# Reordering the head of a decoder layer: x in four pieces, its norm weights first, the identity first, half of the squares later

### Which function is being tuned?

```python
u = rms_norm(x, attn_norm_w)                       # mean of squares over the 2048 columns
z, xbc, dt, q, k, v, gates = split(u @ w_in)       # 2048 x 16960
y_ssm  = ssd(conv(xbc), softplus(dt), ...) @ w_ssm_out
y_attn = sliding_window_attention(q, k, v) @ w_attn_out
h = x + (sigmoid(g_ssm) * y_ssm + sigmoid(g_attn) * y_attn) @ w_o
h = h + (gelu(conv(gate)) * val) @ w_ffn_out       # gate, val = rms_norm(h) @ w_ffn_in
out = rms_norm(h, final_norm_w)
```

### What does the change do?

x comes in four column pieces of 512 instead of two of 1024. Order of the transfers before: x half 0, all parameters, weights 0, x half 1, weights 1. After: x piece 0, the 16 norm columns of the parameters, weights 0, x pieces 1 and 2, weights 1, x piece 3, the other parameter columns. GpSimd makes the identity first, with a semaphore of its own. The fillers go from 9 and 14 to 13 and 18. ScalarE and VectorE do the first weight unit after two normalised tiles instead of four, and ScalarE squares the first half of x after the fourth weight unit instead of after the first. The clearing of `rstd` goes away.

```diff
@@ -211,10 +211,10 @@
         hi_ready, lo_ready, unit_used = sem("hi_ready"), sem("lo_ready"), sem("unit_used")
         pair_free = {A: sem("pair_a_free"), B: sem("pair_b_free")}
 
-        x_landed = [[sem(f"x_landed{t}{j}") for j in range(2)] for t in range(TT)]
+        x_landed = [sem(f"x_landed{j}") for j in range(4)]
         h1_landed = [sem(f"h1_landed{t}") for t in range(TT)]
-        par_landed, fw_landed = sem("par_landed"), sem("fw_landed")
-        consts_ready, squares_done = sem("consts_ready"), sem("squares_done")
+        norm_landed, par_landed, fw_landed = sem("norm_landed"), sem("par_landed"), sem("fw_landed")
+        ident_ready, consts_ready, squares_done = sem("ident_ready"), sem("consts_ready"), sem("squares_done")
         mean_ready, rstd_ready = sem("mean_ready"), sem("rstd_ready")
         panel_added, rb_ready, rt_turned = sem("panel_added"), sem("rb_ready"), sem("rt_turned")
         norm_turned, uh_ready, u_ready = sem("norm_turned"), sem("uh_ready"), sem("u_ready")
@@ -257,8 +257,8 @@
         def _(sp):
             def load_x(j):
                 for t in range(TT):
-                    c = slice(j * (D // 2), (j + 1) * (D // 2))
-                    sp.dma_start(x_tok[:, t, c], x_v[t][:, c]).then_inc(x_landed[t][j], 16)
+                    c = slice(j * W5, (j + 1) * W5)
+                    sp.dma_start(x_tok[:, t, c], x_v[t][:, c]).then_inc(x_landed[j], 16)
 
             def load(s, d, src, kt, w):
 
@@ -278,12 +278,14 @@
                 for i in range(k // 2):
                     stream(s + i, d, name, 2 * i, 2, c, W5)
 
-            for i in range(2):
-
-                load_x(i)
-                if i == 0:
-                    sp.dma_start(par[:], params).then_inc(par_landed, 16)
-                stream(U_DT + i, 0, "in", 8 * i, 8, C_DT, P)
+            load_x(0)
+            sp.dma_start(par[:, 0:KD], params[:, 0:KD]).then_inc(norm_landed, 16)
+            stream(U_DT, 0, "in", 0, 8, C_DT, P)
+            load_x(1)
+            load_x(2)
+            stream(U_DT + 1, 0, "in", 8, 8, C_DT, P)
+            load_x(3)
+            sp.dma_start(par[:, KD:PW], params[:, KD:PW]).then_inc(par_landed, 16)
             rows(U_KV, 0, "in", C_K, KD)
             def group(g, d):
                 for i in range(4):
@@ -351,9 +353,12 @@
 
         @block.gpsimd
         def _(po):
+            po.memset(ident[:], 0.0)
+            po.drain()
+            po.affine_select(out=ident[:], in_=ident[:], compare_op=ALU.not_equal, fill=1.0,
+                             base=0, pattern=[[-1, P]], channel_multiplier=1).then_inc(ident_ready, 1)
             po.memset(neghalf[:], -0.5)
             po.memset(inv_w[:], 1.0 / GW)
-            po.memset(ident[:], 0.0)
             po.memset(masks[:], 1.0)
             po.memset(strict[:], 1.0)
             for h in range(AH):
@@ -362,10 +367,6 @@
             po.iota(disti[:, 0:P], [[-1, P]], base=0, channel_multiplier=1)
             po.iota(disti[:, P:3 * P], [[-1, 2 * P]], base=P, channel_multiplier=1)
             po.drain()
-            po.affine_select(out=ident[:], in_=ident[:], compare_op=ALU.not_equal, fill=1.0,
-                             base=0, pattern=[[-1, P]], channel_multiplier=1)
-            po.drain()
-            po.memset(rstd[:], 0.0).then_inc(consts_ready, 1)
 
             for i in (0, 2):
                 po.affine_select(out=masks[:, i, :], in_=masks[:, i, :], compare_op=ALU.is_ge, fill=0.0,
@@ -443,27 +444,29 @@
 
             def x_squares(j):
 
+                for i in range(2):
+                    act.wait_ge(x_landed[2 * j + i], 16 * TT)
                 for t in range(TT):
-                    act.wait_ge(x_landed[t][j], 16)
                     act.drain()
                     last = act.activation(xsq[:], x_tok[:, t, j * (D // 2):(j + 1) * (D // 2)], ACT.Square,
                                           accum_out=ss[:, t, j:j + 1])
                 return last
 
-            def norm_hi(name, base, panel):
-
-                for k in range(4 * panel, 4 * panel + 4):
+            def norm_hi(name, base, panel, part=slice(0, 4)):
+
+                for k in range(4 * panel, 4 * panel + 4)[part]:
                     act.wait_ge(norm_turned, base + k + 1)
                     act.activation(uHL[:, k, 0, :], ps[:, M + k % 4, 0:SEQ], ACT.Identity,
                                    scale=pcol(name, k)).then_inc(uh_ready, 1)
 
 
-            norm_hi("attn_norm", 0, 0)
+            norm_hi("attn_norm", 0, 0, slice(0, 2))
             hi_of(0, 0)
-            x_squares(0)
+            norm_hi("attn_norm", 0, 0, slice(2, 4))
             for i in range(1, 4):
                 norm_hi("attn_norm", 0, i)
                 hi_of(i, 0)
+            x_squares(0)
             hi_of(4, 0)
             x_squares(1).then_inc(squares_done, 1)
             hi_of(5, 0)
@@ -473,6 +476,7 @@
                 hi_of(u, 0)
 
             act.wait_ge(dt_abs, 1)
+            act.wait_ge(par_landed, 16)
             act.activation(dtw[:, 1, :], dtw[:, 1, :], ACT.Exp, scale=-1.0)
             act.activation(dtw[:, 7, 0:1], par[0:SH, PC["a_log"]:PC["a_log"] + 1], ACT.Exp).then_inc(dt_exp, 1)
             for u in range(8, 10):
@@ -853,15 +857,18 @@
                 ve.drain()
                 ve.tensor_scalar(ssum[:, t0:t1], ssum[:, t0:t1], 1.0 / D, EPS, ALU.mult, ALU.add).then_inc(mean_ready, 1)
 
-            def norm_lo(name, base, panel):
-                for k in range(4 * panel, 4 * panel + 4):
+            def norm_lo(name, base, panel, part=slice(0, 4)):
+                for k in range(4 * panel, 4 * panel + 4)[part]:
                     ve.wait_ge(uh_ready, base + k + 1)
                     ve.scalar_tensor_tensor(out=uHL[:, k, 1, :], in0=ps[:, M + k % 4, 0:SEQ], scalar=pcol(name, k),
                                             in1=uHL[:, k, 0, :].bitcast(F32), op0=ALU.mult,
                                             op1=ALU.subtract).then_inc(u_ready, 1)
 
 
-            for i in range(4):
+            norm_lo("attn_norm", 0, 0, slice(0, 2))
+            lo_of(0, 0)
+            norm_lo("attn_norm", 0, 0, slice(2, 4))
+            for i in range(1, 4):
                 norm_lo("attn_norm", 0, i)
                 lo_of(i, 0)
             lo_of(4, 0)
@@ -899,6 +906,7 @@
 
             W = lambda i: dtw[:, i, :]
             ve.wait_ge(half_kept, 1)
+            ve.wait_ge(par_landed, 16)
             ve.tensor_tensor(W(0), ps[0:SH, A, 0:SEQ], hb[0:SH, 0], ALU.add).then_inc(pair_free[A], 1)
             ve.drain()
             ve.tensor_tensor(W(0), W(0), rt[0:SH, :], ALU.mult)
@@ -940,7 +948,7 @@
 
             atanh_start()
             lo_of(9, 0)
-            ve.wait_ge(consts_ready, 2)
+            ve.wait_ge(consts_ready, 1)
 
             def dt_side(u):
                 if u == 0:
@@ -1408,11 +1416,10 @@
 
             def turn_first(k):
                 if k < KD:
-                    if k % (KD // 2) == 0:
-                        for t in range(TT):
-                            pe.wait_ge(x_landed[t][k // (KD // 2)], 16)
+                    if k % 4 == 0:
+                        pe.wait_ge(x_landed[k // 4], 16 * TT)
                     if k == 0:
-                        pe.wait_ge(par_landed, 16)
+                        pe.wait_ge(norm_landed, 16)
                     turn_norm(x_tok, 0, k)
 
             def turn_rstd(n):
@@ -1428,11 +1435,11 @@
                 for _ in range(n):
                     pe.transpose(ps[:, B, 0:P], ident[:], ident[:])
 
-            pe.wait_ge(consts_ready, 1)
-            keep_busy(9)
+            pe.wait_ge(ident_ready, 1)
+            keep_busy(13)
             for k in range(4):
                 turn_first(k)
-            keep_busy(14)
+            keep_busy(18)
 
             for i in range(2):
                 columns(U_DT + i, 0, A, KD, 8 * i, 8, w=P, before=lambda kk: pe.wait_ge(u_ready, kk + 1),
```

### What did one profiled run look like?

One profiled execution on the slowest core, in us unless ns is written; L12 is line 12 of the kernel. 1 busy time (PEld: TensorE's weight loads), 2 busy tenths in 40 slices (PEclk: granted clock), 3 DMA queues, 4 the chain that ended last, 5 costly groups with the idle time before them and its releaser, 6 DMA issues.

```text
span 1938.9 us, 28968 instructions
## 1 busy us (share of the span) xinstructions
PE 1921.0 (99%) x10273; PEld 1634.6 (84%) x10273; DVE 1265.0 (65%) x1534; ACT 1084.6 (56%) x1474; POOL 33.5 (2%) x80
## 2 busy tenths in 40 slices
PE   8999999999999999999999999999999999999998
PEld 7888888888887878888888888888888888888886
DVE  6777788777868975544454555776776666744454
ACT  6567756676556764444344445666666666534443
POOL 1000000000000100000000000000000000000000
PEclk9999999999999999999999999999999999999999
DMA  7766676666654437666666565666666656665564
GB/s 222 209 186 173 196 205 176 192 174 204 197 154 135 133 122 217 193 188 196 195 193 195 175 228 195 197 187 186 191 189 194 187 184 187 192 200 192 194 195 141
DMA packets 294134, 362.05 MB, mean 187 GB/s; under 512 B 10864, under 2 KB 217776, under 8 KB 292656
## 3 DMA queue, kind: packets, MB, share of 16 engines
q1 hardware_dynamic: 294064, 361.12, 61.0%
HBM read 358.91 MB, written 2.16 MB: 186 GB/s over the span
## 4 chain that ended last, share of the span: by engine, by line
PE 97%; DVE 1%; ACT 1%; issue 0%; DMA 0%; DVEq 0%; SPq 0%; POOLq 0%; POOL 0%; ACTq 0%
PE ps L1373 35%; PE ps L1375 18%; PE ps L1358 13%; PE ps L1359 13%; PE ps L1360 13%; PE ps L1561 1%; PE ps L1489 1%; PE ps L1502 1%; PE ps L1513 0%; PE ps L1562 0%; PE ps L1550 0%; PE ps L1406 0%; DMA par<-params 0%; DVE lo L847 0%; ACT hi L437 0%
## 5 line engine op out<-in xcount | busy, mean ns | idle before, releaser
L847 DVE TENSOR_TENSOR lo<-raw,hi 128x1024 fp32r<-128x1024 f32 x658 | 801.6, 1224 | 520.7 <-ACT hi L437 515.1
L1373 PE MATMUL ps<-uHL,hi 128*128 128x512 f32 x2960 | 1042.3, 396 | 1.3 <-DVE uHL L859 1.0
L437 ACT ACTIVATE hi<-raw 128x1024 fp32r<-128x1024 f32 x658 | 688.9, 1055 | 519.3 <-PE ps L1360 386.0
L1375 PE MATMUL ps<-uHL,lo 128*128 128x256 f32 x2960 | 829.1, 280 | 0.0
L1373 PEld LDWEIGHTS ps<-uHL,hi 128*128 128x128 f32 x2960 | 554.9, 187 | 131.7 <-issue 5.0
L1375 PEld LDWEIGHTS ps<-uHL,lo 128*128 128x128 f32 x2960 | 559.9, 189 | 0.1
L1360 PE MATMUL ps<-hi,aL 128*128 128x512 f32 x384 | 149.6, 390 | 0.0
L1360 PE MATMUL ps<-hi,hL 128*128 128x512 f32 x352 | 137.0, 389 | 0.0
L1359 PE MATMUL ps<-lo,hH 128*128 128x512 f32 x352 | 137.0, 389 | 0.0
L1358 PE MATMUL ps<-hi,hH 128*128 128x512 f32 x352 | 137.0, 389 | 0.0
L442 ACT ACTIVATE hb<-ps 128x512 f32<-128x512 f32 x92 | 54.7, 595 | 124.1 <-PE ps L1375 124.1
(11 more groups left out here) (190 smaller groups left out, 1644.8 us busy)
## 6 DMA issues: line engine op xcount, KB each, us to landing
raw<-w_in SPq DMA_DIRECT2D x266, 512.0 KB, 4.3
raw<-w_ffn_in SPq DMA_DIRECT2D x176, 512.0 KB, 3.7
raw<-w_ffn_out SPq DMA_DIRECT2D x88, 512.0 KB, 4.3
raw<-w_ssm_out SPq DMA_DIRECT2D x64, 512.0 KB, 4.3
raw<-w_attn_out SPq DMA_DIRECT2D x32, 512.0 KB, 4.3
raw<-w_o SPq DMA_DIRECT2D x32, 512.0 KB, 4.3
rows_b<-cum_rows SPq DMA_DIRECT2D x8, 1024.0 KB, 6.6
x_tok<-x SPq DMA_DIRECT2D x4, 512.0 KB, 6.8
```

The source lines that it names most:

```text
L437: act.activation(hi[:, s % SLOTS, :], raw[:, s % SLOTS, :], ACT.Copy).then_inc(hi_ready, 1)
L847: ve.tensor_tensor(lo[:, s % SLOTS, :], raw[:, s % SLOTS, :], hi[:, s % SLOTS, :].bitcast(F32), ALU.subtract).then_inc(lo_ready, 1)
L1373: pe.matmul(ps[:, pair + c, :], w_hi, uHL[:, kk].rearrange("p a n -> p (a n)"), start=kk == 0, stop=False)
L1375: last = pe.matmul(ps[:, pair + c, 0:SEQ], w_lo, uHL[:, kk, 0, :], start=False, stop=kk == k - 1)
```

### How long did it take before?

| | |
|---|---|
| three runs | 1941.22 us median (1940.36 to 1941.28) |
| profiled execution | 1941.04 us; span in the profile 1938.9 us |
| TensorE busy | 1921.0 us, 99% |
| VectorE, ScalarE, GpSimd busy | 65%, 56%, 2% |
| granted TensorE clock | 0.999 |
| DMA | 362.05 MB, 187 GB/s mean |
| chain that ended last | TensorE 97%, VectorE 1%, ScalarE 1% |

### Did it help?

New time over old: 0.9987, so close to no change.

| | before | after |
|---|---|---|
| median of 22 runs | 1940.72 us (1940.34 to 1941.35) | 1938.20 us (1937.75 to 1938.91) |
| ratio | | 0.9987, interval 0.9981 to 0.9992 |
| profiled execution, its span | 1941.04 us, 1938.9 us | 1938.91 us, 1937.2 us |
| TensorE busy | 1921.0 us | 1922.5 us |

The kernel became 2.5 us, or 0.13%, faster, where 1.6 us was forecast. Note that the profiled execution after is the longest of its 22, 0.7 us above the median. This turns out to matter.

A forecast was written before the change was run, and what follows sets the result against it. TensorE was taken as the bound, busy without a gap from 22.8 us on; its first projection matmul moves from 12.68 to about 11.1 us, so 1941.2 - 1.6 = 1939.6 us, range 1938.3 to 1941.1.

The forecast's parts named there:

- the order of the transfers: Head: 512 KB of x and 8 KB of parameters first, landing at about 5.3 us in place of 7.62.
- The feared late landing of the small rows of parameters: Head, case for a slower end: parameters land only at 7.6 us, four extra fillers cost 0.85 us, 1942.1 us.
- 18 fillers at 0.214 us: After the first transposes end at 7.25 us: fillers take 3.84 us, so the first projection matmul comes at about 11.1 us.
- The term of -0.85 us for four more fillers: Before the first projection: 18 fillers in place of 14 take 0.85 us more than before.
- the weights' path: Before the first projection: landing, two normalised tiles, high part 1.06 us, low part 1.23 us; ready near 9.4 us, ahead of filler.
- the 6.8 us forecast: Head: landing of the first weights at about 6.8 us, by the same count of data moved.
- the first round: Start of the projection: no term of its own; after the first matmul the chain was said to keep its pitch.
- squares: Moved behind the fourth weight unit: end near 27 us, before the row of scales is wanted at about 30 us.
- busy without a gap from 22.8 us on: TensorE after the head: no gap from 22.8 us on, so the 1.6 us gained should reach the end.
- its starting point: Time of the kernel before, 1941.2 us, from which the 1.6 us gain was subtracted.

### Why was the prediction right in direction and short by 0.9 us?

**The cause of the gain, as forecast: the order of the transfers.** The forecast was that the first piece of x (512 KB) and 8 KB of parameters land at about 5.3 us in place of 7.62, where 1 MB of x and all parameters came first. The trace has 5.28 us. That the new order is the main cause is shown from both sides: the kernel before with the new order of transfers alone took 1938.42 us, 2.17 us less than the 1940.59 beside it, and the changed kernel with the old order took 1940.79 us. The other parts of the change, taken together, moved the time by no more than some tenths. Which of the earlier landings counts is less simple. The first weights land earlier too, at 7.3 us in place of 9.1. In three profiles of the changed kernel with other numbers of fillers, the chain of waits goes through that landing (7.45 to 7.64 us) and not through x. The feared late landing of the small rows of parameters did not come.

**The step that failed: "18 fillers at 0.214 us" set the start of the projection at 11.1 us.** I took the price of a filler, one of the identity transposes that fill TensorE's time, from one trace as fixed. In the profiled execution of the changed kernel it held (0.213 us, start at 10.78 us), but that was the longest of 22. In other profiles with the new transfers a filler took 0.111 us, and the start came when the weights' low part was ready, at 9.89 us with 14 later fillers and 10.04 us with 18 earlier ones. The term of -0.85 us for four more fillers is then not paid: with 14 in place of 18 the kernel took 1938.31 us, no less than the change's 1938.20. With no later filler at all it took 1939.88 us, 1.6 us of the gain lost, and the start was still that of the low part, 9.84 us; TensorE ran at half pace until 13.6 us. So TensorE's first projection moves from 12.46 us by up to 2.6 us, not 1.6, and the part that had to be sized was the weights' path: landing, high part 1.06 us, low part 1.23 us. Its forecast of 9.4 us against 9.65 in the profile after, and 9.8 to 10.0 in the three others, was close, though the landing came 0.5 to 0.8 us later than the 6.8 us forecast; the prediction let the wrong one of the two end last. That most executions of the changed kernel start this early is inferred from these profiles and from the times, as only one execution of it was profiled.

**A term left out: the first round.** Before, the first round of the projection (two products and two transposes) ran at half pace (0.99 us against 0.57), and the forecast put nothing down for it. In the profiled pair this alone is worth 0.41 us. It is not a cost of running dry: in the kernel before with two fillers more, and no wait, the first product still took 0.78 us against 0.48.

**A term wrongly set to zero: squares.** The forecast held that they end before the row of scales is wanted. They do, but VectorE's low part of the sixth unit stands behind the mean in program order, and TensorE waited 0.24 us for it. The kernel with the new transfers alone, where the squares stand as before, has no such wait. Undoing this alone was not tried. The forecast also took TensorE as busy without a gap from 22.8 us on. Later it waits twice for VectorE, 1.2 to 1.3 us each time, but alike in both profiles, so the lead passes on.

**Beside these steps, and what stays open.** Three things lie outside the steps above; the second and the third have no cause found.

- The forecast time of 1939.6 us is 1.4 us above the measured 1938.20. Of this, 0.5 us is its starting point: it took 1941.2 us from three runs of the kernel before, and the median of 22 is 1940.72. The other 0.9 us is the gain, 2.5 us in place of 1.6.
- Time less span is 2.09 us in the median for the kernel before (31 runs) and 1.72 for the changed one, so that about 0.37 us of the 2.5 us lie outside the profiled span, where the forecast had put nothing. The 1.74 us of the kernel with the old transfers and of the one with the new transfers alone say that neither the transfers nor the early identity is needed for it. Both share, among other things, one semaphore for a whole piece of x where the kernel before has one for each 128 tokens of it; no run isolates the cause. In the spans alone the median went from 1938.5 us (31 runs; 1938.7 in 19 others) to 1936.5 us: 2.0 to 2.2 us against 1.6 forecast. With the new transfers alone it went to 1936.7 us, 1.8 us.
- Between 655 and 697 us, where the change does nothing, five of the eight profiles lose 0.42 to 0.44 us against the other three, by the starts of the same VectorE instructions. The kernel before with two more fillers loses it; the kernel before, the changed one and the one without later fillers do not. So a difference of this size between the spans of two single profiles, or in the spread of the times, need not come from the head. The profile with 14 later fillers is 0.9 us ahead of that of the change until then and ends 0.5 us ahead.

The chances were placed well (0.94 on within 0.2%, measured 0.13%). The range, 1938.3 to 1941.1 us, was too high at its low end by 0.1 us. Two things made it so: its starting point was 0.5 us high, and it held only one pace for the fillers. From the median of 22 runs the same range would have held the result by its width, with the filler step as wrong as before.

### What carries over to other kernels?

At the head of a kernel that one engine then bounds to the end, order the transfers by what the first instructions need, and cut the first pieces to that: with the new transfers alone, which take 0.8 MB out from ahead of the first transposes, the kernel gained 2.2 us of the 2.5, 1.8 us of it in the profiled span. Then ask which landing binds next; here it was that of the first weights. Fillers that end before the awaited data cost nothing, and without the later ones the kernel was 1.6 us slower. Before pricing filler or any TensorE work of the first microseconds, read the same instruction's time at two places of the trace, or in two profiles; if they differ by a factor of two, sum the path both ways. Moving small work later on one engine must be followed through the program order of the engine that waits for it.

### What was not expected of the hardware?

TensorE has two paces in the head, a factor of two apart: 0.213 or 0.111 us for a filler, 0.33 or 0.19 us for a weight load, 1.07 or 0.57 us for a round. These fit the two levels of its clock, 1.2 and 2.4 GHz, but the granted clock reads 1.00 in all these stretches. So the column does not show it here, the instructions' own times must be read, and that it is the clock is inferred. The point of the rise differs between profiles where TensorE's work is the same: the changed kernel issues the same instructions to TensorE with 18 later fillers and with 14, up to the fourteenth of them, and it was quick from about 10.7 us on in the profile of the one and from about 5.8 us on in that of the other. "TensorE: Matmul & The Clock Gate" of the Trainium skill, in Part 1 on the clock gate, states that the engine starts at the lower level and that the point of the rise differs between runs of one kernel; the traces agree, with instruction times and not the column as the sign.

What TensorE did before the rise differs: in the kernel before it had stood idle from 6.2 to 7.75 us and was slow until about 13.3 us; with the new transfers alone it worked without a gap from 3.98 us, and its fillers were quick from 7.25 us on; without the later fillers it idled for 2.6 to 3 us before the projection and was slow until 13.6 us. But the changed kernel with the old transfers had the longest gap ahead of the first transposes of x, 3.1 us, and was quick from about 10.7 us on, so the gap alone does not put them in order. The spread of the times, 0.5 us (10 runs) for the kernel with the new transfers alone and 1.8 us (10 runs) where the gap was 3.1 us, would fit a role of the gap, but does not prove one: part of a spread can be the 0.4 us that five of the eight profiles lose between 655 and 697 us.

The quick pace was reached after nothing but transposes. Part 4 of the same page of the Trainium skill says that transposes do not bring on the full rate; here they did, 14 fillers in 1.56 us, and the measurement decides.
